# A hybrid decoder layer: residual stream with features on partitions, norms without transposes, roots spread by a trip through DRAM

## What was changed

The residual stream lies with features on partitions from input to output: `hF` is [features of a chunk, 8 chunks, 1024 tokens], `hM` the same with 512 tokens, and the input, the output, `h1` and `h2` are laid out so in DRAM. A norm squares two chunks of 512 tokens on ScalarE, sums over partitions with one-column matmuls (`sums_of`), and takes the roots on GpSimd, where they lie with tokens on partitions. To bring the root of each token to all partitions the roots are written to a row of DRAM (`store_root`) and read back with a broadcast (`load_root`) into `rsF` or `rsM`; for the first and the last norms, the halo and the memory it is done by matmuls against the identity instead (`spread_on_pe`). VectorE then scales straight into `uF` or `uM`. The squares of a stream are taken where it is produced or from an early load, and the tile that is scaled is loaded once more into `xst`. The norms of attention and convolution scale `mixT` ahead of the output projection (`mscale`), whose two parts become one chain. The norm ahead of the cross-attention is a cast; its root enters the scores' exponential. The gains come as columns or lie in the precomputed product. The output projections swap the roles of weights and activations. The plan's places change with it.

```diff
-PRE = 6
-HSTEP = 90
+PRE = 4
+HALVES = [3, 91, 179, 267, 367, 455, 543, 631]
...
-            out += [("o", j, fh, n, b) for b in out_blocks(j)]
+            for s in range(2):
+                out += [("o", j, fh, n, s, d) for d in range(4 * n, 4 * n + 4)]
+                if j == 0 and s == 0:
+                    out.append(("oh", j, fh, n))
...
+def spread_on_pe(ck):
+
+    return ck[0] in ("XH", "NH", "MEM") or ck in (("FN", 0, 0), ("FN", 0, 1), ("N1", 0), ("FN", 7, 1), ("FIN", 3, 0), ("FIN", 3, 1))
...
+            u0 = base[j + 1] - 16
+            xn = [u0 + k for k in (1, 2, 5, 6, 9, 10, 13, 14)]
+            for s in range(2):
+                ck = ("FN", j + 1, s)
+                if not spread_on_pe(ck):
+                    put(u0 - 8, "bld", ck)
+                    for q in range(4):
+                        i = 4 * s + q
+                        put(u0 - 5 + i if i < 2 else xn[i - 2] + 1, "xload", ck, q)
+                    scaled(ck, xn[4 * s:4 * s + 4])
 
...
+    k = b1 + HALVES[7] + 92
+    put(k, "bc", ("FN", 7, 1))
     for q in range(4):
...
     if H:
-        for q in range(2):
-            for i in range(2):
-                put(2 * q - 6, "sq", ("N1", H, q), i)
-            put(2 * q - 6, "newton", ("N1", H, q))
-            for i in range(2):
-                put(2 * q - 4, "xn", ("N1", H, q), i)
-                put(2 * q - 3, "T", ("N1", H, q), i)
+        put(-14, "bld", ("N1", H))
+        for q in range(4):
+            put(((-9, -8, -5, -4) if H == 4 else (-14, -13, -8, -6))[q], "xload", ("N1", H), q)
+            put(((-6, -5, -2, -1) if H == 4 else (-9, -7, -5, -3))[q], "xn", ("N1", H), q)
...
+    for q in range(4):
+        put(38 + 2 * q, "hM", H, q)
     put(43, "newtonM", H, 1)
+    put(44, "bst", ("M", H, 1))
+    put(46, "bld", ("M", H, 1))
     put(49, "newtonM", H, 0)
-    for m in range(8):
-        put(43 + m * 3 // 4, "mo", H, 1, m // 4, m % 4)
-        put(49 + m * 3 // 4, "mo", H, 0, m % 2, m // 2)
-    put(43, "gM", (H, "xat"))
+    put(50, "bst", ("M", H, 0))
+    put(52, "bld", ("M", H, 0))
+    for part in range(2):
+        for i in range(2):
+            put((55 if part == 0 else 49) + i, "mscale", H, part, i)
+    for d in range(8):
+        put(57 + d, "mo", H, d)
     if H < 7:
         put(44, "cs", H + 1)
-    for q in range(2):
...
+    sums0 = lambda nk, sq, ss, root: sums(nk, [base + k for k in sq], [base + k for k in ss], base + root)
+    sums0(("N2", H), [59, 61, 63, 65], [61, 63, 65, 67], 67)
+    for q in range(4):
+        put(59 + 2 * q, "cast", H, q)
...
+    sums0(("H2", H), [85, 86, 87, 88], [87, 88, 89, 90], 90)
...
+    rs_d = nc.dram_tensor("roots", [48, 512], F32, kind="Internal")
-    hF = sb("hF", [128, 8, D], F32)
+    hF = sb("hF", [128, KC, 1024], F32)
-    hM = at("hM", [128, 4, D], F32, hM_addr)
+    hM = at("hM", [128, KC, 512], F32, hM_addr)
-    xst = [at(f"xst{i}", [128, D], F32, xst_addr + 4096 * i) for i in range(2)]
+    xst = [at(f"xst{i}", [128, 2, 512], F32, xst_addr + 4096 * i) for i in range(2)]
+    rsF = sb("rsF", [128, 2, 512], F32)
+    rsM = sb("rsM", [128, 2, 512], F32)
-    gF = sb("gF", [128, D], F32)
...
+        def chain_of_u(out, pairs, ready, *names):
+
+            for i, (a, b) in enumerate(pairs):
+                for x in seen.need((*ready, i // 2)):
+                    e.wait_ge(*x)
+                m = e.matmul(out, lhsT=a, rhs=b, start=i == 0, stop=i == len(pairs) - 1)
+            m.then_inc(*pe_full.tick(*names))
...
+                r0 = (d % 4) * 128
+                chain(ps[:, b, :], [(wv[f // 4][:, f % 4, r0:r0 + 128], act[:, f, s * 512:(s + 1) * 512]) for f in range(FH)],
                       ("bank", unit), *[("tileread", (j, "out", fh, n, p)) for p in range(3)],
-                      *([("actfree", j, fh)] if n == 1 else []))
...
-        def transposes(nk, i):
-            key = ("T", nk, i)
+                      *([("actfree", j, fh, s)] if n == 1 else []))
+
+
+        def sums_of(nk, q):
+
+            key = ("ss", nk, q)
             b = open_bank(key, "x")
-            t = xn[r_xn.take((nk, i))]
-            for s in seen.need(("xn", nk, i), ("consts",)):
-                e.wait_ge(*s)
-            for kc in range(KC):
-                m = e.transpose(psb(b)[:, kc * 128:(kc + 1) * 128], t[:, kc * 128:(kc + 1) * 128], identb)
-            m.then_inc(*pe_full.tick(("bank", key), ("xnread", nk, i)))
+            t = sq_dst(nk, q)
+            for s in seen.need(("sq", nk, q), ("ones",)):
+                e.wait_ge(*s)
+            n = t.shape[1]
+            for blk in range(blocks(nk)):
+                for i in range(n):
+                    m = e.matmul(ps[:, b, blk:blk + 1], lhsT=t[:, i, blk * 128:(blk + 1) * 128], rhs=ones[:, 0:1],
+                                 start=i == 0, stop=i == n - 1)
+            m.then_inc(*pe_full.tick(("bank", key), ("sqread", nk, q)))
+
+        def spread(ck):
+
+            key, nk = ("bc", ck), root_of(ck)
+            b = open_bank(key, "x")
+            t = smb[r_sm.of(nk)]
+            for s in seen.need(("halves", nk), ("consts",)):
+                e.wait_ge(*s)
+            for blk in range(blocks(nk)):
+                for i in range(2):
+                    m = e.matmul(ps[:, b, blk * 128:(blk + 1) * 128], lhsT=t[:, i, blk:blk + 1].to_broadcast([128, 128]), rhs=identb,
+                                 start=i == 0, stop=i == 1)
+            m.then_inc(*pe_full.tick(("bank", key), ("smfree", nk)))
 
 
...
+        def mo_unit(H, d):
+            n, r0 = d // 4, (d % 4) * 128
+            wv = [tile(tM, (H, "mo", part, n), 4, 512) for part in (1, 0)]
+            key = ("mo", H, d)
+            b = open_bank(key, "m")
+            for i, part in enumerate((1, 0)):
+                for kc in range(4):
+                    for s in seen.need(("mw", H, part, kc // 2)):
+                        e.wait_ge(*s)
+                    m = e.matmul(ps[:, b, :], lhsT=wv[i][:, kc, r0:r0 + 128], rhs=mixT[:, part * 4 + kc, :],
+                                 start=i == 0 and kc == 0, stop=i == 1 and kc == 3)
...
+            r0 = (d % 2) * 128
+            chain(ps[:, b, :], [(wv[:, kc, r0:r0 + 128], mixT[:, kc, :]) for kc in range(KC)],
+                  ("bank", key), ("tileread", (H, "vo", d // 2)), ("mixfree", H, "xo"))
...
+        def square(nk, q):
+
+            r_sq.take((nk, q))
+            if in_ring(nk):
+                r_xs.of((nk, q))
+            prev = r_sq.prev((nk, q))
+            src, ready = sq_src(nk, q)
+            for s in seen.need(*ready, ("sqread", *prev) if prev is not None else None):
+                e.wait_ge(*s)
+            e.activation(out=sq_dst(nk, q)[:, :, :], in_=src, func=AF.Square).then_inc(
+                *act_norm.tick(("sq", nk, q), *([("xread", nk, q)] if nk[0] == "X" and nk[1] else [])))
+
+        def spread_out(ck):
+
+            key = ("bc", ck)
+            name, dst = rs_place(ck)
+            r_rs[name].take(ck)
+            prev = r_rs[name].prev(ck)
+            for s in seen.need(("bank", key), ("rsread", prev) if prev is not None else None):
+                e.wait_ge(*s)
+            e.copy(out=dst, in_=ps[:, B.of(key), 0:128 * blocks(ck)]).then_inc(*act_out.tick(("free", key), ("rs", ck)))
+
+        def cast(H, q):
+
+            for s in seen.need(("hMw", H, 2 * q), ("hMw", H, 2 * q + 1), ("uMfree", H, "conv")):
+                e.wait_ge(*s)
+            e.copy(out=pair(uM, q, 0), in_=pair(hM, q, 0)).then_inc(*act_norm.tick(("cast", H, q)))
 
...
+        def scale(ck, q):
+
+            src, ready = xn_src(ck, q)
+            dst, over = xn_dst(ck, q)
+            name, rs = rs_place(ck)
+            n = src.shape[1]
+            for s in seen.need(*ready, *over, ("rs", ck), ("gcol",)):
+                e.wait_ge(*s)
+            for i in range(n):
+                g = gain_of(ck) + n * q + i
+                m = e.scalar_tensor_tensor(out=dst[:, i, :], in0=src[:, i, :], scalar=gcol[:, g:g + 1], in1=rs, op0=ALU.mult, op1=ALU.mult)
+                m.then_inc(*dve_norm.tick(*([("u", ck, q), ("xread", ck, q), ("rsread", ck)] if i == n - 1 else [])))
+
+        def final(ck, q):
+            t, s = ck[1], ck[2]
+            j = job_of("f2", t)
+            name, rs = rs_place(ck)
+            dst = pair(hF, q, s)
+            for x in seen.need(("rs", ck), ("sq", ("F", t, s), q)):
+                e.wait_ge(*x)
+            for i in range(2):
+                g = GC_FIN + 2 * q + i
+                m = e.scalar_tensor_tensor(out=dst[:, i, :], in0=dst[:, i, :], scalar=gcol[:, g:g + 1], in1=rs, op0=ALU.mult, op1=ALU.mult)
+                m.then_inc(*dve_norm.tick(*([("fin", j, q, s), ("rsread", ck)] if i else [])))
+
+        def mscale(H, part, i):
+
+            rs = rsM[:, part, :].rearrange("p (o n) -> p o n", o=1).to_broadcast([128, 2, 512])
+            t = mixT[:, 4 * part + 2 * i:4 * part + 2 * i + 2, :]
```

(134 more changed lines are left out.)

615 lines of the change are left out of this document (274 added, 341 removed).

## The program it belongs to

```python
def rms_norm(x, gain):
    xf = x.astype(jnp.float32)
    y = xf * lax.rsqrt(jnp.mean(xf * xf, axis=-1, keepdims=True) + RMS_EPS)
    return (y * gain.astype(jnp.float32)).astype(x.dtype)

def swiglu(u, w_in, w_out):                       # D_MODEL 1024, D_FF 2816
    gate, up = jnp.split(u @ w_in, 2, axis=-1)
    return (jax.nn.silu(gate) * up) @ w_out

# reference(): one layer
h = h + 0.5 * swiglu(rms_norm(h, g_ffn1), w_ffn1_in, w_ffn1_out)
u = rms_norm(h, g_mix)
proj = u @ w_mix_in                               # q, k, v, B, C, xc
attn = sliding_window_attention(q, k, v, sinks)   # window 128, rotary q and k
conv = short_gated_conv(xc, gate_b, gate_c, conv_w)
mixed = concatenate([rms_norm(attn, g_attn_out), rms_norm(conv, g_conv_out)])
h = h + mixed @ w_mix_out
h = h + memory_cross_attention(rms_norm(h, g_xattn), rms_norm(mem, g_mem), w_xq, w_xkv, w_xo)
h = h + 0.5 * swiglu(rms_norm(h, g_ffn2), w_ffn2_in, w_ffn2_out)
out = rms_norm(h, g_final)
```

## The kernel as it stood

| what | value |
|---|---|
| time, median of 3 runs | 2830.51 us (2829.1 to 2855.51) |
| span of the profiled execution, slowest core | 2821.1 us |
| spans of the 8 cores | 2795.4 to 2821.1 us |
| TensorE matmul busy | 2664.1 us (94%) |
| TensorE weight load busy | 1365.9 us (48%) |
| VectorE busy | 1551.3 us (55%) |
| ScalarE busy | 874.9 us (31%) |
| GpSimd busy | 364.8 us (13%) |
| granted TensorE clock, mean of the core | 0.984 |
| HBM read, written | 535.45 MB, 55.71 MB |

### One profiled run, no edit

The page is one execution under the profiler, slowest core; times in us unless marked ns, Lnnn a source line. Parts: engine busy times, 40 slices in busy tenths (PEclk is TensorE's granted clock), DMA queues, the critical chain, the costliest instruction groups (busy, mean ns, idle before and its releaser), DMA issues.

```text
span 2821.1 us, 45494 instructions; the slowest of 8 cores (2795.4 to 2821.1 us)
## 1 busy us (share of the span) xinstructions
PE 2664.1 (94%) x15326; PEld 1365.9 (48%) x15326; DVE 1551.3 (55%) x2942; ACT 874.9 (31%) x1996; POOL 364.8 (13%) x677
## 2 busy tenths in 40 slices
PE   5999899989999999899979999999999989999997
PEld 2545444554455445544544455445544544464443
DVE  3543466547654765466537654665476546654434
ACT  3213433323331334222424332333133422243111
POOL 2101100111111111101111111111111110111000
PEclk9999999999999999999999999999999999999999
DMA  8768594565757546845567547575755694645653
GB/s 189 127 131 145 154 203 97 113 151 114 185 152 170 96 109 179 211 77 120 124 154 164 142 120 163 119 193 134 166 94 121 148 246 69 120 116 107 166 91 85
DMA packets 118387, 392.57 MB, mean 139 GB/s; under 512 B 13712, under 2 KB 19472, under 8 KB 118160
## 3 DMA queue, kind: packets, MB, share of 16 engines
q0 software_dynamic: 68288, 235.14, 47.0%
q1 hardware_dynamic: 49872, 154.50, 15.9%
HBM read 535.45 MB, written 55.71 MB: 210 GB/s over the span
## 4 chain that ended last, share of the span: by engine, by line
PE 82%; DMA 8%; DVE 4%; issue 3%; ACT 2%; POOL 0%; DVEq 0%; SPq 0%; ACTq 0%; POOLq 0%
PE ps L653 78%; DMA h<-hM 3%; DVE xn L1190 2%; DMA xst<-h 1%; PE ps L696 1%; DMA hM<-h 1%; DMA wt<-w_ffn_in 1%; DMA xst<-x 1%; DVE hF L1199 1%; PE ps L811 1%; ACT junk L989 1%; PE ps L848 1%; PE ps L837 1%; PE ps L825 1%; PE ps L739 0%
## 5 line engine op out<-in xcount | busy, mean ns | idle before, releaser
L653 PE MATMUL ps<-uF,wt 128*128 128x512 bf16 x5632 | 1286.0, 381 | 7.2 <-DMA wt<-w_ffn_in 6.3
L653 PEld LDWEIGHTS ps<-uF,wt 128*128 128x128 bf16 x5632 | 548.6, 98 | 646.4 <-issue 28.9
L653 PE MATMUL ps<-wt,act 128*128 128x512 bf16 x2816 | 638.2, 382 | 0.5 <-DVE sg L1162 0.5
L968 ACT ACTIVATE sg<-ps 128x512 f32<-128x512 f32 (+1 forms) x374 | 216.4, 579 | 914.2 <-PE ps L653 825.2
L653 PEld LDWEIGHTS ps<-wt,act 128*128 128x128 bf16 x2816 | 275.6, 99 | 325.8 <-issue 12.9
L1162 DVE SCALAR_TENSOR_TENSOR sg<-sg,ps 128x512 f32<-128x512 f32 (+1 forms) x374 | 247.0, 660 | 262.6 <-ACT sg L968 261.6
L1177 DVE SCALAR_TENSOR_TENSOR hF<-ps,hF 128x512 f32<-128x512 f32 x256 | 176.8, 691 | 343.9 <-PE ps L653 327.2
L1170 DVE TENSOR_TENSOR act<-sg,ps 128x512 bf16<-128x512 f32 x352 | 242.0, 688 | 129.3 <-PE ps L653 113.0
L653 PE MATMUL ps<-uM,wt 128*128 128x512 bf16 x1088 | 257.3, 379 | 16.6 <-DVE mx L1468 12.8
L653 PE MATMUL ps<-wt,mixT 128*128 128x256 bf16 (+1 forms) x1536 | 244.1, 308 | 3.6 <-ACT uF L1002 2.9
L1542 POOL DMA_DIRECT2D wt<-w_ffn_in x176 | 96.0, 549 | 727.4 <-PE ps L653 530.0
(11 more groups left out here) (167 smaller groups left out, 2043.2 us busy)
## 6 DMA issues: line engine op xcount, KB each, us to landing
wt<-w_ffn_in POOLq DMA_DIRECT2D x176, 512.0 KB, 8.0
wt<-w_ffn_out POOLq DMA_DIRECT2D x64, 512.0 KB, 6.1
hF<-x SPq DMA_DIRECT2D x32, 512.0 KB, 16.1
wt<-w_cx POOLq DMA_DIRECT2D x32, 512.0 KB, 7.3
h<-hF SPq DMA_DIRECT2D x32, 512.0 KB, 7.1
hM<-h SPq DMA_DIRECT2D x32, 512.0 KB, 9.6
wt<-w_mo POOLq DMA_DIRECT2D x32, 512.0 KB, 6.7
wt<-kq POOLq DMA_DIRECT2D x32, 512.0 KB, 4.7
```

Source lines behind the costliest of these rows:

```text
L653: m = e.matmul(out, lhsT=a, rhs=b, start=i == 0, stop=i == len(pairs) - 1)
L968: e.activation(out=t[:, 0:n], in_=ps[:, B.of(unit), 0:n], func=AF.Tanh, scale=0.5).then_inc(*act_gate.tick(("sg", unit)))
```

## Measured

The kernel now needs 17.9% more time.

The changed kernel takes 3343.84 us (median of 4 runs, 3318.71 to 3358.91) against 2829.81 us of the kernel before in the same comparison: 514 us more. The ratio is 1.1795, with a 95% interval of 1.1711 to 1.1879. The profiled execution has a span of 3329.6 us on its slowest core; the eight cores lie between 3243.2 and 3329.6 us, so it is no matter of one core.

What follows compares the result with a forecast made beforehand. The prediction took TensorE to bound the kernel, busy for 2664 of 2821 us. Its terms, -5 - 53 + 5 + 5 + 3 = -45, were to bring 2830 to about 2788 us, range 2745 to 2838.

Steps and rivals of the forecast that it cites:

- TensorE's own work: 1056 transposes (84.2 us) give way to about 1300 one-column matmuls (78 us), projections keep their columns: about -5 us.
- Waits ahead of the transposes: At borders of tiles and halves, hM's reload leaves the path; two thirds of some 80 us gained: 53 us.
- The end: After the last squares, sums, root, spreading, scalings and stores of 512 tokens form one chain: about 5 us more.
- The last half's roots feeding the last job: At the last FFN job, which the last half's roots feed at once: perhaps 5 us lost.
- DMA delay: In the transfers, roots written as single words and doubled loads of the stream: perhaps 3 us lost.
- No room lost: In SBUF: the prediction names no loss of room and has no term for the ring of mixer weights.
- The sum: Whole kernel: -5 - 53 + 5 + 5 + 3 = -45, so 2830 becomes about 2788 us.
- The strongest way to the other side: Root trips and extra loads queue ahead of mixer loads; eight halves wait some 10 us each: about 2910 us; slower 0.15.

## Looking back

### Why the prediction was wrong

The forecast was 2788 us, with 0.65 for faster. The kernel takes 3344 us, beyond the range (2745 to 2838) and on the other side.

**The main cause is how the roots are written to DRAM.** A store of 512 roots, four on each of 128 partitions, goes out as 512 pieces of one 4-byte word, and words that lie side by side in the row come from different pieces. 42 such stores, 84 KB in all, cost 479 of the 514 us: with the words of each store set 64 bytes apart in a longer row (and one early transfer that fills it), all trips and waits kept, the kernel took 2865.0 us. What costs is where the words lie, not how many pieces there are or how small they are: 512 pieces of 16 bytes took 2907.3 us, 128 of them 2899.6 us. The likely reading is that the words lie too close together; but the step between the four words of one partition grew along with their distance, from 512 bytes to 8 KB, and no run tells the two apart. (The kernels with a changed store leave out bringing the roots to the right tokens; their times count, not their outputs.) Whether the 35 to 42 us between the 16-byte pieces and the words apart come from four pieces still sharing 64 bytes was not tested on its own. The Trainium skill, "DMA: Bandwidth & Descriptors", Specifications, says that transfers under 512 bytes make the DMA engine read, modify and write. All four kinds of store lie under that, and three are fast, so that rule alone does not tell them apart; that updates of neighbouring words have to wait for each other would fit, and no run here shows it.

It reached TensorE in three ways. VectorE stood for 285.3 us ahead of the mixer's scaling, and the FFN's gates behind it in the same list let TensorE stand for 160.2 us. Other transfers slowed too: the FFN weights landed in 12.4 us, and in 8.8 with the words apart. And TensorE's granted clock was lower, 0.91 in the mean and 0.97 with the words apart; after a stand of 5.42 us it was 0.54.

**The second cause is the ring of mixer weights**, which gets the SBUF that is left over and fell from five tiles to three because of the new buffers. The prediction has no term for it, so it stood at nothing. It stayed hidden behind the first: a fourth tile alone gave nothing (3370.6 us), on top of roots spread by TensorE it gave 98 us (3098.1 to 3000.5), on top of 16-byte stores 71 us (2899.6 to 2828.7). The kernel with both edits, 16-byte stores and a fourth tile, takes what the kernel before takes (ratio 0.9989).

Point by point:

- *TensorE's own work, about -5 us: sums in place of transposes.* Held. The transposes (84.2 us) gave way to sums that take 54.7 us and 1.4 more for the halo and the memory, less than the 78 us forecast. With the words apart, in a trace that lacks no matmul, TensorE is busy for 2655.6 us against 2664.1, at a granted clock of 0.97 against 0.98.
- *Waits ahead of the transposes, -53 us, two thirds of those put down to the reload of `hM`.* Failed. These waits (104.2 us) did go, but others came in their place, on the squares, the gates, `mixT` and the roots spread by TensorE. With 16-byte stores and four tiles TensorE's waits sum to 188 us in the profiled run, against 141 us before, and the time is that of the kernel before. The likely reason is that the chain these waits belonged to, from the stream's end through sum and root to the scaled tile, is still there with more links; no run tested that, and those stores still cost 35 us more than words apart.
- *The end, where one norm of 512 tokens is a single chain, +5 us.* Held. From the last FFN matmul to the end of the span it was 14.8 us before and is 20.5 us in the changed kernel.
- *The last half's roots feeding the last job, +5 us.* Too small: TensorE stood for 3.7 and 12.4 us for `uF` there, 16 us in all.
- *DMA delay by roots written as single words and by the doubled loads of the stream, +3 us.* This is the step that failed. The single words cost 479 us side by side. The doubled loads are all still there in the kernel with the words apart, which is 35 us above the kernel before, and TensorE's waits on `w_mo` alone are 49.4 us in it.
- *No room lost.* The sum has no term for the smaller ring of mixer weights: 71 us with 16-byte stores, 98 us with the mixer's roots spread by TensorE.
- *The sum.* Its terms give -45, so 2785 us and not 2788; that changes nothing above.
- *The strongest way to the other side, 2910 us: root trips and extra loads in one queue make each half wait.* Right in kind, since the mixer did wait for its root trips, but with the wrong main mechanism: moving `hM`'s reloads and the rotary tables out of the queue ahead of them left the time at 3358.5 us, though on two of eight cores VectorE's wait was shorter (173.9 and 171.7 us, from 285.3 and 260.6). And it priced each half at 10 us; VectorE stood for 285.3 us over the eight, some 36 us each.

What the page before could not show was a store of that kind; it had none. What it did show was that VectorE's list holds the gates of the FFN, so that any late input of a norm is a wait of the whole kernel, and that the DMA engines were busy for 40 to 90% in nearly every slice.

### What to carry to other kernels

A transfer that writes single words side by side in DRAM is not priced by its bytes. Set the words 64 bytes apart, or write what one partition holds in one piece (the load then has to bring back the order, which the kernels timed here leave out), and look at the landing time of small stores in the list of transfers before anything else. New buffers take room from whatever gets the rest of SBUF: count the tiles of that ring before and after. And a cause can hide another: a fourth tile in the ring that gives nothing alone gave 71 to 98 us once the stall ahead of it was gone, so a null result beside a large stall says little.

### What the runs showed of the hardware

- 512 words of 4 bytes side by side landed in 13.8 and 19.9 us in the median (mixer's roots, others); 64 bytes apart in 5.5 and 7.1; as 16-byte pieces in 7.4 and 7.3 (128 of them), 7.5 and 8.0 (512 of them).
- The slow stores take time from transfers of another queue. The weights' queue moved the same 68288 packets and 235.14 MB in 49.0% of 3329.6 us (1631 us of the 16 engines) with the words side by side, and in 46.9% of 2864.6 us (1343 us) with the words apart; SyncE's queue took 812 and 624 us of them for 119184 and 119232 packets.
- The busy share of the DMA engines hardly shows this (24.4 against 21.8% for SyncE's queue). The landing times do.
